# Own scores of the second layer: from zero-padded keys to 64-row products in both row halves of the array

## The edit

The keys are no longer padded: KTT holds the transposed keys of all heads, copied by one full copy. Each pair of heads takes two products of 64 rows and 256 columns, one in each row half of the array, and the results of the two row halves go to two PSUM banks. Two pairs share the two banks, so a call of `scores` now does four products, and there are four calls in place of eight. `mask` still reads a whole bank in each step, eight in all; it now writes the same head of two pairs. The calls and the masks take other places between the blocks. The zeroing is gone.

```diff
-        KTZ = at("KTZ", A1 + 18, [P, 2, 2, 2 * P])
+        KTT = at("KTT", A1 + 18, [P, 2, 2 * P])
...
-            def scores(ch, i):
+            def scores(ch, g):
 
                 def work():
                     side_taken(pe, ("k",), ("bq", ch))
-                    out = begin(("sc", ch, i))
-                    mm(out, QT[:, ch, i, :], KTZ[:, ch].rearrange("p o k -> p (o k)"), start=True, stop=True).then_inc(s_side, 1)
+                    outs = [begin(("sc", ch, g, o)) for o in range(2)]
+                    for i in range(2):
+                        for o in range(2):
+                            rows = slice(o * DH, (o + 1) * DH)
+                            ins = mm(outs[o][:, i * 2 * P:(i + 1) * 2 * P], QT[rows, ch, 2 * g + i, :], KTT[rows, ch, :],
+                                     start=True, stop=True)
+                            if i == 1:
+                                ins.then_inc(s_side, 1)
                 return work
...
-            single("bmq", 0, {1: [s_(0, 0)], 2: [s_(0, 1)], 4: [s_(0, 2)], 5: [s_(0, 3)], 7: [bq_turn(1)]})
-            pair("mv1", MHI, MLO, {0: [mqb_turn], 1: [s_(1, 0)], 2: [s_(1, 1)], 3: [s_(1, 2)], 4: [s_(1, 3)], 5: [p_(0, 0)], 6: [p_(0, 1)],
+            single("bmq", 0, {1: [s_(0, 0)], 4: [s_(0, 1)], 7: [bq_turn(1)]})
+            pair("mv1", MHI, MLO, {0: [mqb_turn], 1: [s_(1, 0)], 3: [s_(1, 1)], 5: [p_(0, 0)], 6: [p_(0, 1)],
                                    7: [mem_scores(2, 0)]})
...
-            act.wait_ge(s_ktz0, 1)
-            side_full(act, ("k",))
-            s = side(("k",)).rearrange("p (a t) -> p a t", a=2)
-            A(KTZ[0:DH, :, 0, :], s[0:DH], ACT.Copy)
-            side_read(A(KTZ[DH:P, :, 1, :], s[DH:P], ACT.Copy), ("k",))
+            copy_side(KTT[:, :, :].rearrange("p a t -> p (a t)"), ("k",))
...
-            def mask(ch, i):
-                side_full(dve, ("sc", ch, i))
-                side_read(TT(SM[:, ch, i], side(("sc", ch, i)).rearrange("p (o k) -> p o k", o=2), bc(window[:, :], 2), ALU.add),
-                          ("sc", ch, i))
+            def mask(ch, g):
+                for o in range(2):
+                    name = ("sc", ch, g, o)
+                    side_full(dve, name)
+                    side_read(TT(SM[:, ch, 2 * g:2 * g + 2, o], side(name).rearrange("p (i k) -> p i k", i=2), bc(window[:, :], 2),
+                                 ALU.add), name)
...
-            nc.vector.memset(KTZ[:, :, :, :], 0.0).then_inc(s_ktz0, 1)
...
             mask(0, 0)
+            w_low(80, 81)
             mask(0, 1)
-            w_low(80, 81)
-            mask(0, 2)
-            mask(0, 3)
             maxima(0)
             w_low(81, 83)
             mask(1, 0)
+            w_low(83, 84)
             mask(1, 1)
-            w_low(83, 84)
-            mask(1, 2)
-            mask(1, 3)
             maxima(1)
```

More of the change, by code:

```diff
@@ L286, in build @@
         s_zero, s_flip, s_carry = sem("s_zero"), sem("s_flip"), sem("s_carry")
-        s_blo, s_kr, s_ktz0, s_qr, s_sneg, s_sexp = (sem(n) for n in ("s_blo", "s_kr", "s_ktz0", "s_qr", "s_sneg", "s_sexp"))
+        s_blo, s_kr, s_qr, s_sneg, s_sexp = (sem(n) for n in ("s_blo", "s_kr", "s_qr", "s_sneg", "s_sexp"))
         def bc(ap, n):
@@ L1857, in q_rotate @@
                 ins.then_inc(s_qr, 1)
-            def mask(ch, i):
-                side_full(dve, ("sc", ch, i))
-                side_read(TT(SM[:, ch, i], side(("sc", ch, i)).rearrange("p (o k) -> p o k", o=2), bc(window[:, :], 2), ALU.add),
-                          ("sc", ch, i))
+            def mask(ch, g):
[4 more added lines that the diff above has]
+                                 ALU.add), name)
             def maxima(ch):
                 c = slice(8 * ch, 8 * ch + 8)
-                side_taken(dve, ("sc", ch, 3))
+                side_taken(dve, ("sc", ch, 1, 1))
                 steps.then(nc.vector.tensor_reduce(smax[:, c], SM[:, ch].rearrange("p i o k -> p (i o) k"), AX.X, ALU.max))
```

## The program it belongs to

```python
def sliding_window_sink_attention(q, k, v, sinks):
    # q [B,S,16,64] and k [B,S,4,64] with rotary positions; blocks of 128 queries, 256 keys
    ...
    scores = jnp.einsum('bnqhgd,bnkhd->bnhgqk', qb, k2).astype(jnp.float32) * (SWA_HEAD_DIM ** -0.5)
    ...
    scores = jnp.where(mask[None, :, None, None], scores, -jnp.inf)
    ...
    m = jnp.maximum(jnp.max(scores, axis=-1, keepdims=True), sink)
    p = jnp.exp(scores - m)
    p = p / (jnp.sum(p, axis=-1, keepdims=True) + jnp.exp(sink - m))
    o = jnp.einsum('bnhgqk,bnkhd->bnqhgd', p.astype(v2.dtype), v2)
    return o.reshape(b, s, SWA_WIDTH)
```

## Baseline

| what | value |
|---|---|
| time, median of 3 runs | 495.83 us (494.46 to 496.53) |
| the profiled execution's own time | 496.42 us |
| its span, slowest core | 494.6 us (cores 486.5 to 494.6) |
| TensorE busy (PE) | 479.0 us, 97% |
| VectorE busy (DVE) | 335.5 us, 68% |
| ScalarE busy (ACT) | 299.6 us, 61% |
| chain that ended last | PE 74%, DVE 8%, DMA queue of SyncE 7%, ACT 5% |
| score products, line 761 | 8, in 16 passes, from 416.5 to 435.1 us |
| zeroing of KTZ, line 1896, VectorE | 0.912 us, once, at 397.8 us |
| key copies, lines 1322 and 1323, ScalarE | 0.596 and 0.594 us, at 415.3 and 415.9 us |

### One profiled run, no edit

How to read it: one execution, slowest core, us unless ns; L and a number is a source line. 1 busy time by engine, 2 the same in 40 slices (tenths; PEclk the granted TensorE clock), 3 DMA queues, 4 the chain that set the end, 5 groups by cost and what they waited for, 6 DMA issues and landing times.

```text
span 494.6 us, 6635 instructions; the slowest of 8 cores (486.5 to 494.6 us)
## 1 busy us (share of the span) xinstructions
PE 479.0 (97%) x2480; PEld 401.0 (81%) x2480; DVE 335.5 (68%) x540; ACT 299.6 (61%) x472; POOL 55.5 (11%) x39
## 2 busy tenths in 40 slices
PE   8997999999899999999999999999999999999995
PEld 7784899788698888888888888888877677678884
DVE  2695799837645365679544365668665998787895
ACT  4774678534472445573435686875447967658764
POOL 0000000044640000067810000000000000000000
PEclk9997999999999999999999999999999999999999
DMA  7942155100130003200236555535529778645481
GB/s 215 289 144 87 44 173 174 38 0 1 45 127 1 0 1 105 67 0 1 79 114 238 193 175 182 213 129 193 168 69 301 254 245 260 211 145 197 153 299 59
DMA packets 21362, 66.64 MB, mean 135 GB/s; under 512 B 4051, under 2 KB 4435, under 8 KB 20947
## 3 DMA queue, kind: packets, MB, share of 16 engines
q1 hardware_dynamic: 21187, 66.22, 41.5%
q10 hardware_dynamic: 144, 0.01, 0.0%
HBM read 65.69 MB, written 0.52 MB: 134 GB/s over the span
## 4 chain that ended last, share of the span: by engine, by line
PE 74%; DVE 8%; SPq 7%; ACT 5%; issue 3%; DMA 2%; DVEq 0%; ACTq 0%
PE Z L440 15%; PE Z L442 14%; PE Z L441 14%; PE S L418 4%; PE Z L461 3%; PE Z L462 3%; PE Z L463 3%; SPq L859 3%; PE S L597 2%; DVE w_lo L1371 2%; PE S L617 2%; ACT w_hi L897 2%; SPq L836 2%; PE S L761 1%; PE S L777 1%
## 5 line engine op out<-in xcount | busy, mean ns | idle before, releaser
L1371 DVE TENSOR_TENSOR w_lo<-w_raw,w_hi 128x1024 fp32r<-128x1024 f32 x107 | 128.2, 1229 | 46.0 <-ACT w_hi L897 45.8
L897 ACT ACTIVATE w_hi<-w_raw 128x1024 fp32r<-128x1024 f32 x107 | 109.0, 1055 | 36.3 <-DMA w_raw<-in_a_in 16.5
L440 PE MATMUL Z<-w_hi,XS 128*128 128x512 f32 x192 | 78.6, 409 | 2.5 <-ACT VP L1005 2.0
L442 PE MATMUL Z<-w_hi,XS 128*128 128x512 f32 x192 | 75.0, 391 | 0.0
L441 PE MATMUL Z<-w_lo,XS 128*128 128x512 f32 x192 | 74.9, 390 | 0.0
L1993 POOL TENSOR_TENSOR E<-E,T 128x512 f32<-128x512 f32 x14 | 23.2, 1656 | 189.1 <-ACT E L1017 188.7
L440 PEld LDWEIGHTS Z<-w_hi,XS 128*128 128x128 f32 x192 | 36.2, 188 | 9.7 <-ACT VP L1005 2.4
L442 PEld LDWEIGHTS Z<-w_hi,XS 128*128 128x128 f32 x192 | 36.0, 188 | 7.8
L441 PEld LDWEIGHTS Z<-w_lo,XS 128*128 128x128 f32 x192 | 36.2, 188 | 6.5 <-issue 0.2
L440 PE MATMUL Z<-w_hi,MHI 128*128 128x512 f32 x64 | 28.0, 438 | 1.1 <-DVE w_lo L1371 1.1
L1498 DVE TENSOR_TENSOR E<-CW 128x512 f32<-128x512 f32 x28 | 26.0, 970 | 0.0
(11 more groups left out here) (303 smaller groups left out, 1066.5 us busy)
## 6 DMA issues: line engine op xcount, KB each, us to landing
w_raw<-in_a_in SPq DMA_DIRECT2D x39, 512.0 KB, 3.9
w_raw<-in_b_in SPq DMA_DIRECT2D x24, 512.0 KB, 4.5
w_raw<-in_mem_kv SPq DMA_DIRECT2D x16, 512.0 KB, 4.6
w_raw<-in_a_out SPq DMA_DIRECT2D x12, 512.0 KB, 4.1
w_raw<-in_b_out SPq DMA_DIRECT2D x12, 512.0 KB, 4.7
x_raw<-in_x SPq DMA_DIRECT2D x7, 512.0 KB, 14.1
w_raw<-in_kv SPq DMA_DIRECT2D x4, 512.0 KB, 6.3
MT<-in_memt SPq DMA_DIRECT2D x1, 1024.0 KB, 4.8
```

Of the source, the lines that this page charges most:

```text
L440: mm(bank(j), hi(k), wh, start=(n == 0), stop=False)
L442: ins = mm(bank(j), lo(k), wh, start=False, stop=end)
L897: A(w_hi[slot(u)][:, :, :], w_raw[slot(u)][:, :, :], ACT.Copy).then_inc(s_w_hi, 1)
L1371: TT(w_lo[slot(u)][:, :, :], w_raw[slot(u)][:, :, :], w_hi[slot(u)][:, :, :].bitcast(F32), ALU.subtract)\
```

## Expected

The prediction took TensorE to bound the kernel where the change acts: 2.6 us less for the score products, some 0.5 us lost to turns, leaving 2.1 us. It forecast 493.7 us, with a range from 491.9 to 496.3 us.

## Measured

About level: a run takes 0.37% less time than it did.

| | time | ratio to before, 95% interval |
|---|---|---|
| before, 20 runs | 495.93 us median (493.68 to 499.09) | 1 |
| after, 20 runs | 494.4 us median (491.46 to 497.9) | 0.9963 (0.9945 to 0.9982) |

The change saves 0.37%, that is 1.8 us (0.9 to 2.7 us); the ratio is the one on record and not the quotient of the two medians. The profiled execution of after took 497.9 us, the slowest of its twenty, with spans of 484.8 to 496.1 us by core; that of before took 496.42 us, with 486.5 to 494.6 us.

What follows compares the result with a forecast made beforehand.

Steps and rivals of the forecast that it cites:

- TensorE bounds the kernel where the scores are: At the score products: TensorE is busy for all 5.00 us from 415 us and all 10.00 us from 450 us.
- its gain reaches the end: From the scores to the kernel's end: what TensorE sheds arrives there, since weight loads start when it frees slots.
- a staircase of five steps: In each group of four score products: only one half's second pass overlaps the other's first; 1.08 us, four groups 4.3 us.
- the 2.6 us forecast: Score products on TensorE: four groups take 4.3 us against 6.9 us before, so 2.6 us less, before the turns.
- eight turns between the full array and its halves: Around the score calls: each turn exposes part of a 0.19 us weight load, 0.05 to 0.1 us, some 0.5 us in all.
- all eight padded products add 0.86 us: Score products before the change: each adds 0.86 us in two passes of 512 columns, 6.9 us for eight.
- zeroing and the shorter key copy: Key preparation: the zeroing of 0.9 us and the shorter copy lie beside TensorE and bring almost nothing.
- the second group of the second half: In the scores: this group needs the bank read at 430.6 us; a few tenths of waiting at most.
- the end keeps a few tenths: Near the end: VectorE waits for ScalarE, close behind TensorE, and may keep a few tenths of the gain.

## Looking back

### Why the prediction was right, and where it was wrong

The measured cause first: TensorE bounds the kernel while it computes the scores, and the row halves cut the score products from eight additions of 0.86 us (6.9 us) to four of 1.26 us (5.0 us), 1.9 us less; the kernel became 1.8 us (0.9 to 2.7 us) faster. With the padded 128-row products put back, and with them the zeroing and the two key copies, but the four calls, their banks and places kept, a call cost 1.73 us and the kernel took 0.9998 (0.9967 to 1.0029) of its time before. Some 0.2 us more were saved on most cores because the first product no longer waits for a second key copy; that is read from the traces, and no run changed it alone.

- That TensorE bounds the kernel where the scores are, and that its gain reaches the end: right. On core 5 the stretch from the first score product to the final mix fell from 36.4 to 34.3 us, and the rest to the end stayed, 41.7 and 41.6 us.
- That the two halves overlap only in part, in a staircase of five steps (1.08 us for four products), because the two passes of one product are neighbours in the queue: wrong. The eight passes start in four pairs 7 ns apart, and with all products in one half they start singly, a call costs 0.86 us more, which is the full overlap, and the kernel took 1.0023 (0.9990 to 1.0056) of its time before. Even with both products of one half ahead of both of the other in the program there were four pairs. Set against eight padded products, the overlap is worth 3.4 us in all, not the 2.6 us forecast.
- That eight turns between the full array and its halves cost 0.05 to 0.1 us each, 0.5 us in all: the mechanism was right, the size was not. The four turns there and back cost 0.39 us each, 1.6 us, which is 0.2 us for each of the eight. I had taken a part of one weight load (0.19 us); what happens is that loads don't run ahead of a turn at all, and each turn delays both the first pass behind it and the next one. With the turns doubled, each visit paid 0.40 us and the kernel took 1.0021 (0.9993 to 1.0049) of its time before. The Trainium skill, page "TensorEngine Tiling (Array Packing)", section "Key Properties", says that changing the tiling mode drains TensorE, while tiles of one mode load and multiply in parallel. The trace of after fits both: weight loads idle for 0.35 and 0.33 us around the call read, and four pairs within it. The drain itself is seen only in this form, as late loads and late passes.
- The two errors nearly cancel: forecast 2.6 - 0.5 = 2.1 us, measured 3.44 - 1.56 = 1.9 us. The predicted time of 493.7 us, 2.1 us below the 495.83 us then known, therefore came close for a reason that is half luck.
- That all eight padded products add 0.86 us, and that zeroing and the shorter key copy bring almost nothing: nearly right. The first product added 1.08 to 1.43 us, because it waited for the second key copy; with one copy that went away on six of eight cores, which makes 2.1 us saved in all. So the forecast 2.1 us was met with the help of a third term that it put at almost nothing. No wait for the zeroing is in the traces; neither was tried apart. That the second group of the second half may wait for its bank: no such wait is in the trace; the calls there add 1.27 and 1.26 us like the others. That the end keeps a few tenths: it kept none on core 5; on one core of after TensorE waited 0.3 us there for VectorE.
- Unforeseen was how long the wait for the key copy can be, which before left TensorE idle for 0.2 and 0.3 us on two cores. The key copy stands on ScalarE behind a weight unit, and in one core of the profiled execution TensorE waited 1.15 us for it, because the unit's load took 6.74 us. That core was also 2.5 us late before this wait; the two together hide the gain in that execution. Whether the single copy makes such waits rarer or shorter isn't shown.

### What to carry to other kernels

Row halves double the rate of products with 64 rows, but each excursion from the full array and back costs a fixed 0.39 us here. Two passes of 256 columns on each half (one pair of products) gain 0.43 us and so barely break even (0.84 us a visit against 0.86 us for the padded product); four products per excursion gain 0.46 us net. Collect small products into few excursions, and judge such a change by how many there are. For a gain below the spread of executions, compare the same stretch of the program on several cores, not the profiled spans.

### What the runs showed of the hardware

- Two f32 passes in different row halves start 7 ns apart and run at the full rate of 0.216 us per 256 columns each.
- They paired in the same way, 13 ns apart, when the program had both products of one half first.
- The cost of going to 64 rows and back was 0.39 to 0.40 us whether two or four products followed, and whether they overlapped or not. It sits in four delays of about 0.1 us: before the first pass, after it, after the last, and after the first full-array matmul.
